# Moving the softmax scaling of a sparse-attention stage from ScalarE to GpSimd

## The diff under test

The scaling of the probabilities, four multiplications by a per-row scalar for each of the ten groups, moves from ScalarE to GpSimd, where it stands after the rotary step, in the order of the groups. ScalarE's exponentials of group n+2 get a wait for the inverse of group n-2, whose sums they overwrite. The semaphores that tell TensorE and VectorE of a finished scaling stay as they are.

```diff
--- before.py
+++ after.py
@@ -997,17 +997,6 @@
                         ins = S.activation(r, r, ACT.Exp, bias=small[0:m, q:q + 1], accum_out=small[0:m, h:h + 1])
                     ins.then_inc(L["pexp"], 1)
 
-                def normalised(n):
-
-                    t, g = GROUPS[n]
-                    m = rows_of(t)
-                    act.wait_ge(L["inv"], n + 1)
-                    for i in range(4):
-                        h = S_INV + 4 * (n % 2) + i
-                        r = PR[0:m, 4 * (n % 2) + i, 0:NKEYS[t]]
-                        ins = S.mul(r, r, small[0:m, h:h + 1])
-                    ins.then_inc(L["pn"], 1)
-
                 def outputs(n):
 
                     t, g = GROUPS[n]
@@ -1018,7 +1007,6 @@
 
                 exps(0)
                 exps(1)
-                normalised(0)
 
                 act.wait_ge(L["lny"], 2)
                 for c in range(4):
@@ -1033,9 +1021,9 @@
                         job = PT0[n] + q
                         act.wait_ge(L["pt"], job + 1)
                         S.copy(pT[0:kn, c, 0:4 * m], ps[4 + job % 2][0:kn, 0:4 * m]).then_inc(L["pta"], 1)
-                    if n + 1 < len(GROUPS):
-                        normalised(n + 1)
                     if n + 2 < len(GROUPS):
+                        if n >= 2:
+                            act.wait_ge(L["inv"], n - 1)
                         exps(n + 2)
                     if n == 3:
 
@@ -1641,6 +1629,15 @@
                 norm_qk(G, chain, *PARTS[0])
                 rope(pool, G, qkr, *PARTS[0], 19760, L["pch"], n_chain, L["ropeq"], 1)
 
+                for n, (t, g) in enumerate(GROUPS):
+                    m = rows_of(t)
+                    pool.wait_ge(L["inv"], n + 1)
+                    for i in range(4):
+                        h = S_INV + 4 * (n % 2) + i
+                        r = PR[0:m, 4 * (n % 2) + i, 0:NKEYS[t]]
+                        ins = G.tensor_scalar(r, r, small[0:m, h:h + 1], None, ALU.mult)
+                    ins.then_inc(L["pn"], 1)
+
                 def scatter(t, k, table, done):
 
                     m = rows_of(t)
```

## The program it belongs to

```python
def dsa_query_block(blk, k_all, v_all, ik_all, k_chunk, k_top):
    q, qi, wi, q_chunk = blk
    dots = jnp.einsum('bqhd,bsd->bqhs', qi.astype(jnp.float32), ik_all)
    score = jnp.einsum('bqhs,bqh->bqs', jax.nn.relu(dots), wi.astype(jnp.float32))
    score = jnp.where(admissible[None], score, -jnp.inf)
    top_val, top_idx = lax.top_k(score, k_top)
    ...
    logits = jnp.einsum('bqngd,bqknd->bqngk', qg, k_sel) * (HEAD_DIM ** -0.5)
    logits = jnp.where(valid[:, :, None, None, :], logits, -jnp.inf)
    p = jax.nn.softmax(logits, axis=-1)
    o = jnp.einsum('bqngk,bqknd->bqngd', p, v_sel)
```

## Baseline

| what | value |
|---|---|
| time, median of 3 runs | 1517.93 us (1515.37 to 1519.93) |
| profiled execution: its time, its span | 1519.93 us, 1518.0 us |
| TensorE, VectorE busy | 1220.6 us (80%), 750.7 us (49%) |
| ScalarE, GpSimd busy | 376.5 us (25%), 384.0 us (25%) |
| GpSimd busy in the two attention stretches, 340 to 440 and 1084 to 1179 us | 0.00 us, 0.00 us |
| ScalarE busy in these | 65.83 us, 65.40 us |
| of that, line 1008 (the scaling) | 20.87 us, 20.87 us |

### Profiler output for the unedited kernel

One profiled execution on the slowest core, in us unless ns is written; L12 is line 12 of the kernel. 1 busy time (PEld: TensorE's weight loads), 2 busy tenths in 40 slices (PEclk: granted clock), 3 DMA queues, 4 the chain that ended last, 5 costly groups with the idle time before them and its releaser, 6 DMA issues. The chain is left out here.

```text
span 1518.0 us, 14092 instructions
## 1 busy us (share of the span) xinstructions
PE 1220.6 (80%) x5211; PEld 728.5 (48%) x5211; DVE 750.7 (49%) x1541; ACT 376.5 (25%) x836; POOL 384.0 (25%) x212
## 2 busy tenths in 40 slices
PE   3699888945899879999807997896467995999980
PEld 0454525422445456777504544362235454777750
DVE  1109999787626531111152199998783454211114
ACT  2111231235641111111131003312558111111112
POOL 0005999440000120000020079995000011000002
PEclk7799999975899979999958998598658996999995
DMA  9971375240770479999681013011002026699975
GB/s 360 348 233 56 121 279 189 105 190 1 254 267 28 153 249 350 366 364 364 210 301 32 8 28 119 0 64 55 9 6 72 0 80 218 220 368 363 359 255 187
DMA packets 139299, 274.44 MB, mean 181 GB/s; under 512 B 16308, under 2 KB 98588, under 8 KB 132830
## 3 DMA queue, kind: packets, MB, share of 16 engines
q1 hardware_dynamic: 110272, 199.31, 38.1%
q10 hardware_dynamic: 22398, 50.63, 9.8%
q0 software_dynamic: 6560, 23.60, 4.3%
HBM read 237.89 MB, written 52.40 MB: 191 GB/s over the span
## 5 line engine op out<-in xcount | busy, mean ns | idle before, releaser
L409 PE MATMUL ps<-W,arena 128*128 128x256 f32 (+1 forms) x1280 | 348.9, 429 | 9.8 <-DMA W<-in_w_gate 4.3
L409 PEld LDWEIGHTS ps<-W,arena 128*128 128x128 f32 x1280 | 243.0, 194 | 85.5 <-issue 55.3
L419 PE MATMUL ps<-C,arena 128*128 128x128 f32 (+3 forms) x851 | 133.2, 307 | 111.4 <-DVE arena L1323 27.9
L409 PE MATMUL ps<-W,hT 128*128 128x512 f32 (+5 forms) x640 | 192.0, 461 | 1.4 <-DVE gt L1176 1.4
L419 PEld LDWEIGHTS ps<-C,arena 128*128 128x128 f32 (+3 forms) x851 | 111.0, 165 | 145.8 <-issue 56.3
L1250 DVE SCALAR_TENSOR_TENSOR arena<-arena,taps 128x606 f32<-128x606 f32 x180 | 158.9, 952 | 0.2
L409 PEld LDWEIGHTS ps<-W,hT 128*128 128x128 f32 (+1 forms) x640 | 102.4, 181 | 91.4 <-issue 82.4
L409 PE MATMUL ps<-hT,W 128*128 128x64 f32 (+1 forms) x512 | 141.4, 439 | 3.5 <-ACT hT L869 3.5
L648 PE MATMUL ps<-W,hT 128*128 128x512 f32 (+1 forms) x320 | 142.2, 598 | 1.0 <-issue 1.0
L1620 POOL TENSOR_TENSOR arena<-arena 128x512 f32<-128x512 f32 x8 | 89.6, 11194 | 208.6 <-ACT arena L898 208.6
L1647 POOL DMA_INDIRECT x_d<-arena,sid x30 | 28.6, 954 | 433.1 <-DVE sid L1463 409.3
(11 more groups left out here) (217 smaller groups left out, 1182.4 us busy)
## 6 DMA issues: line engine op xcount, KB each, us to landing
W<-in_w_ada SPq DMA_DIRECT2D x48, 1024.0 KB, 6.3
W<-in_w_gate SPq DMA_DIRECT2D x32, 1024.0 KB, 10.4
W<-in_w_up SPq DMA_DIRECT2D x32, 1024.0 KB, 12.8
W<-in_w_down SPq DMA_DIRECT2D x32, 1024.0 KB, 7.7
arena<-x_d SPq DMA_DIRECT2D x33, 512.0 KB, 11.1
y_d<-arena ACTq DMA_DIRECT2D x33, 512.0 KB, 7.1
W<-in_w_in SPq DMA_DIRECT2D x16, 1024.0 KB, 14.8
W<-in_w_out SPq DMA_DIRECT2D x8, 1024.0 KB, 6.6
```

What stands on the lines that cost most here:

```text
L409: ins = T.matmul(out, l, r, start=n == 0, stop=n == len(pairs) - 1, skip_group_check=True)
L419: count(T.transpose(o, i, ident[0:m, 0:m]), done if n == len(outs_ins) - 1 else None)
```

## Forecast, written ahead of the run

VectorE was taken to set attention's pace during selection, then a loop with ScalarE carrying three of its steps. Terms 2.6 - 1.0 + 0.5 - 1.2 gave about +1 us: 1519 us, range 1512 to 1526.

## On the chip

Change in run time: +0.55%.

| | before | after |
|---|---|---|
| time, median of 4 runs (us) | 1516.74 (1515.37 to 1519.93) | 1525.29 (1524.25 to 1527.4) |
| ratio after / before | | 1.0055, 95% interval 1.0034 to 1.0076 |
| profiled execution: time, span (us) | 1519.93, 1518.0 | 1521.48, 1519.7 |

The change makes the kernel slower by 0.55%, with an interval clear of 1: 8.55 us between these medians.

A forecast was written before the change was run, and what follows sets the result against it.

The forecast's parts named there:

- a sum of +1 us: Whole kernel: 2.6 - 1.0 + 0.5 - 1.2 us, called about +1 us, giving 1519 us.
- same: Whole kernel: the case that the time stays the same, given chance 0.57 against faster 0.17 and slower 0.26.
- During VectorE's selection nothing is lost: Attention while VectorE selects keys, busy 12.80 of 15 us: a longer scaling finishes behind the next selection chunk, no effect.
- A scaling costs 6.1 us for four of 512 columns and 3.0 us for four of 256: Scalings on GpSimd, priced from 1.80 us per 606 columns: 6.1 us instead of 2.56, 3.0 us instead of 1.71.
- In layer 1 no change: End of layer 1's attention: scaling from 399.71 would end near 405.8, TensorE transposes only at 407.93, so no change.
- In layer 2 the transposes of the first group behind the selection move back by 2.6 us: Layer 2: scaling from 1145.33 would end near 1151.4, moving the transposes at 1148.82 back 2.6 us or so.
- ScalarE, freed, gives back about 1 us: Layer 2, later groups: scalings no longer sit between copies and exps on ScalarE, giving back about 1 us.
- The last scaling adds 0.5 us: End of layer 2's attention: the scaling at 1171.62 ends the stage; its longer duration adds about 0.5 us.
- The first group starts 0.6 us sooner in each layer: Both layers: first group scaled without waiting behind the second group's exps, about 0.6 us earlier each.
- The strongest way to slower was VectorE holding GpSimd up, 1525 us: Masking delays GpSimd: 2.34 us per 606 columns, exposed scalings add about 6 us, 1525 us; slower overall 0.26.

## Review

### Why the range held and the predicted loss was too small

The main cause: the attention runs in ten groups per layer, numbered from 0, and in layer 2 two of their scalings cost time, that of group 5, the first behind VectorE's last selection, and that of group 9, the last. On GpSimd they take 6.2 us instead of 2.56 us and 3.62 us instead of 1.71 us. With only these two groups of each layer on GpSimd the kernel was 0.35% slower (interval 0.22 to 0.48%), and TensorE idled for 2.74 and 1.58 us in layer 2 until GpSimd had done; with only these two back on ScalarE and the other eight on GpSimd it measured 0.9990 of the time before (0.9978 to 1.0003), though TensorE waited for GpSimd at eight places there too, by 0.46 to 3.39 us. The whole change measured 1.0055 (1.0034 to 1.0076) and, measured once more, 1.0043 (1.0026 to 1.0059).

The prediction was 1519 us, from a sum of +1 us, with "same" as the likeliest case. The loss is several times that sum. 1525.29 us lies in the range, 1512 to 1526, near an upper end that was set by a mechanism that did not occur, so that the range held is in part luck. Point by point:

- *During VectorE's selection nothing is lost.* Right: with groups 0 to 4 of each layer on GpSimd and the later ones on ScalarE the ratio was 1.0005 (0.9984 to 1.0026).
- *A scaling costs 6.1 us for four of 512 columns and 3.0 us for four of 256*, priced by the convolution's TENSOR_SCALAR in proportion to columns. 6.2 us and 3.62 us were measured. Proportion leaves out the part that does not shrink with the width: from 0.613 us at 128 columns to 1.566 us at 512 it is about 2.5 ns per column and 0.3 us besides.
- *In layer 1 no change*, as TensorE would come to the transposes only after GpSimd had done. The size is borne out: the attention took 99.36 us with groups 5 and 9 on GpSimd and 99.74 us without, and GpSimd in layer 1 alone measured 1.0011 (0.9995 to 1.0026). The reason is not: TensorE came earlier and waited for GpSimd by 0.79 to 1.08 us in all four traces. The late transposes of the kernel before, at 407.93 us, followed a stretch with a granted clock of 0.55, in which logits took 4.06 us and modulation rows 3.05 us; after, at 1.00, the same took 2.59 and 1.92 us. That the modulation rows hide the wait is likely but was not tried.
- *In layer 2 the transposes of the first group behind the selection move back by 2.6 us.* Right in size: they began 3.67 to 4.19 us after the inverse on ScalarE and 6.51 to 7.33 us on GpSimd, 2.9 us later by the means of five and four traces, and two turns of the loop went from 13.35 to 16.04 us, 2.7 us. The wait for GpSimd is the cause in two of the four traces. In the other two, the profiled execution of the result among them, TensorE's granted clock was 0.50 there, and it came to the transposes only when the scaling had ended. The same logits ran as slowly in layer 1 of the kernel before, so that clock is not the change's alone; whether the change makes it likelier is open.
- *ScalarE, freed, gives back about 1 us.* Wrong: it gives back nothing. The inverses of groups 7, 8 and 9 of layer 2 follow each other by 6.18 and 6.19 us before and by 6.24 and 6.25 us after. The time that the scaling took on ScalarE became idle time there: before group 9's exponentials, which wait for VectorE's negated maximum, it sat idle for 0.45 us before and 2.10 us after, 1.65 us more, about the 1.71 us of the scaling that left. In these turns the pace is set by the chain from copies through transposes, logits and mask to the exponentials, each waiting for the one before, and the scaling did not stand on it. The timeline of before, then of after:

```profile
1168.43 0.51 ACT L997 ACTIVATE arena<-arena,small 128x256 f32<-128x256 f32 x1 [0.45 <-DVE small L1357]
```

```profile
1170.79 0.51 ACT L997 ACTIVATE arena<-arena,small 128x256 f32<-128x256 f32 x1 [2.10 <-DVE small L1345]
```

- *The last scaling adds 0.5 us.* Mis-sized: it adds 1.2 us. It is 1.9 us longer on GpSimd, but begins 0.28 us after the inverse instead of 1.03 us, as it need not stand behind ScalarE's copies; so the last transposes begin 3.95 us after the inverse instead of 2.79 us. The end from that inverse to the projection went from 7.16 to 8.96 us, 1.8 us as means; traces at the same clock differ by 1.2 us, and the other 0.6 us goes with the clock of the last matmuls, which was high throughout in two of the five traces on ScalarE and in none of the four on GpSimd. The inverse and the transposes of before, then the inverse of after:

```profile
1170.59 0.18 DVE L1370 RECIPROCAL small<-small 128x4 f32<-128x4 f32 x1 [2.20 <-ACT arena L997]
...
1173.38 1.97 PE L419 MATMUL ps<-C,arena 128*128 128x128 f32 x8 [0.42 <-ACT arena L1008]
```

```profile
1172.95 0.18 DVE L1358 RECIPROCAL small<-small 128x4 f32<-128x4 f32 x1 [2.26 <-ACT arena L997]
```

- *The first group starts 0.6 us sooner in each layer*, as it need not stand behind the second group's exponentials. Wrong in size: in layer 1 its transposes began 2.85 us after the inverse before (338.58 to 341.43) and 2.79 us after it now (337.22 to 340.01), and in layer 2 2.84 and 2.78 us. GpSimd took 2.4 us for the four heads where ScalarE took 1.26 us; the wait that was saved went into that.
- *The strongest way to slower was VectorE holding GpSimd up, 1525 us.* The time is near, the mechanism is not the cause: 512 columns took 1.566 us, which is 1.85 us for 606 and not the 2.34 us of that case, and none of the 80 scalings took more than 1.72 us. The 41 us instruction from which the case was drawn ran beside unbroken convolution steps of VectorE and ended 1.1 us after the last of them. The other direction exists, GpSimd holding VectorE up: the same load on idle data, waited for by nobody, stretched a 0.17 us TENSOR_SCALAR to as much as 0.54 us. It cost nothing that the time shows, ratio 1.0005 (0.9991 to 1.0019). The Trainium skill (SBUF — State Buffer, Who interferes with whom) says that a VectorE TENSOR_SCALAR in a mode of two ports and a GpSimd instruction block each other on a shared pair of ports; the stretched instructions agree with it.

With the give-back and the sooner start struck out and the end at its measured length, the sum for layer 2 is 2.7 + 1.8 = 4.5 us; the stage as a whole shows 4.0 us, as its other turns were 0.5 us shorter. That is most of the 5.24 us between the medians of the second measurement (interval from 0.26% of 1515 us, 3.9 us) and less than half of the 8.55 us of the first (from 0.34%, 5.2 us), which rests on four runs each. The rest is not assigned to a place; layer 1's 0.11% is not told from zero.

TensorE's clock has a part in this that is not settled. In both traces in which the transposes of group 5 waited for GpSimd in layer 2, by 2.74 and 2.14 us, the granted clock of the 5 us behind that wait was 0.67, between its two levels of 1.2 GHz (0.5) and 2.4 GHz (1.0), and the second eight transposes took 1.97 us. With the two groups on ScalarE it was 1.00 in the like stretch, and these took 1.14 us. That the idle time lowered it was not tried apart from the wait itself.

### What to carry to other kernels

Before a step moves to a slower, idle engine, ask of each of its instances who waits for it and whether that wait sets the pace: here eight of ten could move at no cost, though TensorE waited for some of them, and the two with too little to hide behind, at a change of pace and at the end, made the loss. Where the time at which another engine comes to the result decides, read it from more than one trace, with the clock beside it: in layer 1 it came from a stretch of low clock. Count time taken off an engine as given back only if that engine sets the pace; idle time ahead of its next step that ends with another engine's result, as ScalarE's 0.45 us already did, says that it does not. Price a small operation by two sizes, not in proportion to one.

### What the runs showed of the hardware that was not expected

- A one-operation TENSOR_SCALAR on GpSimd took 1.566 us for 128x512 f32, where ScalarE's scaling took 0.71 us (four of 512 columns together 2.56 us). The Trainium skill (GPSIMD Engine Reference, Engine selection) calls work with one input roughly line-rate on GpSimd; this case's rows do not bear that out, and the measurement decides: for 128x256 f32 GpSimd took 0.925 us, and a TENSOR_SCALAR of VectorE, at the end of a selection, 0.29 us.
- The convolution's first tap, a TENSOR_SCALAR with two operations (multiply and add), took 0.844 us for 606 columns, less than half of the 1.80 us and more of its taps with one operation. Why was not tried.
- The same eight transposes of the last group took 1.09 us in one trace and 1.97 us in another, at a granted clock of 1.00 and 0.50: with that group on ScalarE they followed 0.42 us of idle time and took 1.97 us in the kernel before and 1.09 us with the other eight groups on GpSimd; with it on GpSimd they followed 1.58 us and took 1.97 us in the run of groups 5 and 9 alone, but 1.09 us in a run of the whole change after the same 1.58 us. Idle time just ahead of them does not settle the clock by itself.
